# FFN input transposed by transfers on SP's queue; w_down and w_up loads reordered

**Profile.** One profiled execution on the slowest core, in us unless ns is written; L12 is line 12 of the kernel. 1 busy time (PEld: TensorE's weight loads), 2 busy tenths in 40 slices (PEclk: granted clock), 3 DMA queues, 4 the chain that ended last, 5 costly groups with the idle time before them and its releaser, 6 DMA issues.

```text
span 3283.9 us, 45875 instructions; the slowest of 8 cores (3261.5 to 3283.9 us)
## 1 busy us (share of the span) xinstructions
PE 2669.6 (81%) x14664; PEld 1367.2 (42%) x14664; DVE 1931.9 (59%) x2896; ACT 1276.3 (39%) x2099; POOL 896.9 (27%) x1041
## 2 busy tenths in 40 slices
PE   0379876478999987878578999996978767999998
PEld 0235333334444443534344544443633343444443
DVE  7945965246747464686345747562596525756744
ACT  1244135335525243232444525342413444534522
POOL 3001454212313122053322313221145321323311
PEclk9789998788999998998689999998998788999999
DMA  9446455983232235100655222243300367223241
GB/s 104 84 126 153 65 73 97 140 258 131 89 103 91 88 118 183 62 23 17 122 186 193 84 98 94 78 154 117 120 25 23 70 153 254 82 90 103 78 144 68
DMA packets 125257, 356.48 MB, mean 109 GB/s; under 512 B 12928, under 2 KB 59648, under 8 KB 109184
## 3 DMA queue, kind: packets, MB, share of 16 engines
q1 hardware_dynamic: 85488, 317.38, 31.0%
q0 software_dynamic: 39536, 36.16, 8.6%
HBM read 321.55 MB, written 86.49 MB: 124 GB/s over the span
## 4 chain that ended last, share of the span: by engine, by line
PE 49%; DVE 17%; issue 12%; ACT 9%; DMA 6%; POOL 5%; SPq 2%; another core or an unknown queue 1%; DVEq 0%; ACTq 0%; POOLq 0%
PE ph L1500 14%; PE ph L1515 11%; PE ph L1350 6%; PE ph L1475 4%; ACT big L829 4%; POOL big L622 3%; DMA big<-x 3%; PE ph L1302 3%; DVE big L1205 2%; PE ph L1271 2%; DVE big L971 2%; DMA big<-s5taps_s 2%; DVE big L1200 2%; DVE big L1136 2%; DVE big L1133 2%
## 5 line engine op out<-in xcount | busy, mean ns | idle before, releaser
L1515 PE MATMUL ph<-big 128*128 128x412 bf16 (+2 forms) x5280 | 985.9, 341 | 60.6 <-DVE big L1205 31.5
L1515 PEld LDWEIGHTS ph<-big 128*128 128x128 bf16 x5280 | 501.2, 98 | 544.4 <-issue 189.3
L829 ACT ACTIVATE big<-ph,big 128x410 f32<-128x410 f32 (+1 forms) x660 | 422.8, 688 | 461.1 <-POOL big L622 324.7
L1200 DVE SCALAR_TENSOR_TENSOR big<-ph,big 128x410 f32<-128x410 f32 (+2 forms) x660 | 405.7, 644 | 277.1 <-ACT big L829 276.2
L1350 PE MATMUL ph<-big 128*128 128x512 bf16 x1920 | 482.1, 402 | 31.3 <-DVE big L1085 31.3
L622 POOL TENSOR_TENSOR big<-big 128x410 bf16<-128x410 f32 (+2 forms) x330 | 319.0, 967 | 682.6 <-ACT big L810 682.6
L1500 PE MATMUL ph<-big 128*128 128x512 bf16 x2112 | 464.2, 383 | 16.4 <-POOL big L622 16.4
L1205 DVE SCALAR_TENSOR_TENSOR big<-ph,big 128x410 f32<-128x410 f32 (+1 forms) x660 | 391.1, 634 | 0.0
L1500 PEld LDWEIGHTS ph<-big 128*128 128x128 bf16 x2112 | 208.2, 99 | 270.7 <-issue 26.7
L1350 PEld LDWEIGHTS ph<-big 128*128 128x128 bf16 x1920 | 194.5, 102 | 254.9 <-issue 79.9
L586 POOL TENSOR_TENSOR big<-big 128x512 bf16<-128x512 f32 x96 | 131.5, 1373 | 502.7 <-DVE big L1085 502.7
(11 more groups left out here) (179 smaller groups left out, 3111.3 us busy)
## 6 DMA issues: line engine op xcount, KB each, us to landing
big<-wU_s SPq DMA_DIRECT2D x99, 1024.0 KB, 5.0
big<-x SPq DMA_DIRECT2D x96, 512.0 KB, 5.3
x_s<-big SPq DMA_DIRECT2D x48, 512.0 KB, 3.6
big<-x_s SPq DMA_DIRECT2D x48, 512.0 KB, 5.1
y<-big SPq DMA_DIRECT2D x48, 512.0 KB, 3.0
big<-wD_s SPq DMA_DIRECT2D x3, 5632.0 KB, 23.6
big<-wI_s SPq DMA_DIRECT2D x24, 512.0 KB, 3.8
big<-s5sum_s SPq DMA_DIRECT2D x6, 2048.0 KB, 11.7
```

The source lines that it names most:

```text
L829: scalar.activation(out=acc[k % 2][vg][:, 0:b - a], in_=pbf((k % 2) * 2 + vg)[:, off:off + b - a], func=AF.Identity, scale=cw[:, ch, 1:2], ...
L1200: vector.scalar_tensor_tensor(out=A_[:, lo:n], in0=pbf((k % 2) * 2 + vg)[:, off + lo - 1:off + n - 1], scalar=cw[:, vg * NCT + c, 0:1], in ...
L1515: inst = tensor.matmul(pbf((k % 2) * 2 + vg)[:, 0:z1 - z0], lhsT=wup[n % NWU][:, kt, vg, (c % 2) * 128:(c % 2 + 1) * 128], rhs=h2T[:, kt, ...
```

**Timings so far.**

| quantity | value |
|---|---|
| time, median of 3 runs | 3288.93 us (lowest 3282.47) |
| profiled execution, its own time | 3285.49 us |
| its span, slowest core (core 1) | 3283.9 us |
| spans of the 8 cores | 3261.5 to 3283.9 us |
| busy: PE, DVE, ACT, POOL | 81%, 59%, 39%, 27% of the span |
| mean granted TensorE clock, core 1 | 0.920 |
| one residual add of 128x512 (L1161), mean | 691 ns, two per tile |
| third sequence, output projection, to the first FFN matmul | 2682.9 to 2774.4 us |
| DMA in 2684 to 2770 us | 0.75 busy, 252 GB/s |

**Reference program.**

```python
x = x + jnp.concatenate([ret, ssm], axis=-1) @ w_out[i]      # output projection
h = _rms_norm(x, norm_ffn[i])
x = x + _conv_ffn(h, w_up[i], conv_w[i], conv_b[i], w_down[i])
...
def _conv_ffn(h, w_up, conv_w, conv_b, w_down):
    z = h @ w_up                                  # 1024 -> 5632 columns
    zp = jnp.pad(z, ((0, 0), (1, 1), (0, 0)))
    z = zp[:, :-2] * conv_w[0] + zp[:, 1:-1] * conv_w[1] + zp[:, 2:] * conv_w[2] + conv_b
    val, gate = jnp.split(z, 2, axis=-1)
    return (jax.nn.gelu(gate) * val) @ w_down     # 2816 -> 1024
```

**Modification.** The eight transposes of each tile leave TensorE and ScalarE's copy goes away. SP issues eight transposing transfers of 128x128 bf16 from `hbs2` to `h2T` per tile in their place (128 per sequence), between the load of one x tile and the store of an earlier x1 tile; the reuse of `hbs2` and the start of the FFN wait for them to land. The first w_up piece is loaded where w_down was, w_down behind the first three w_up pieces. In the down projection, the first token tile of a group waits for each channel tile of `aT` rather than for the last one.

```diff
 # sp_outproj
                 if i == 2:
-                    if s == 0:
-                        sync.wait_ge(*cv_dn[0])
                     sync.wait_ge(*v_mixs[s, 14])
                     sync.wait_ge(*g_mixs[s, 15])
-                    sync.dma_start(out=wdn, in_=wD.rearrange("(c p) n -> p c n", p=128)).then_inc(*l_wdn(s))
+                    load_wup(sync, s, 0, 0)
+                if 2 <= i < 16:
+                    transpose_h2(sync, s, i - 2)
                 if i >= 1:
                     sync.wait_ge(*v_x1[s, i - 1, 1])
                     sync.dma_start(out=x1_d[s, (i - 1) * 128:i * 128, :], in_=x1[(i - 1) % 3]).then_inc(*st_x1[(i - 1) % 3](s, i - 1))
+        def transpose_h2(sync, s, t):
+            sync.wait_ge(*v_hb2[s, t])
+            for kt in range(8):
+                sync.dma_start(out=h2T[:, kt, t * 128:(t + 1) * 128], in_=hbs2[t % 2][:, kt * 128:(kt + 1) * 128], transpose=True).then_inc(*l_h2T[t % 2](s, t, kt))
 # sp_ffn
-            sync.wait_ge(*v_hb2[s, 15])
-            sync.wait_ge(*p_tr2[s, 15])
+            for t in (14, 15):
+                transpose_h2(sync, s, t)
+            sync.wait_ge(*l_h2T[0][s, 14, 7])
+            sync.wait_ge(*l_h2T[1][s, 15, 7])
...
-                for cp in range(NWU):
-                    load_wup(gi, cp)
+                for cp in range(1 if gi == 0 else 0, NWU):
+                    load_wup(sync, s, gi, cp)
                 if gi == 0:
+                    if s == 0:
+                        sync.wait_ge(*cv_dn[0])
+                    sync.dma_start(out=wdn, in_=wD.rearrange("(c p) n -> p c n", p=128)).then_inc(*l_wdn(s))
 # act_outproj
-                if i >= 2:
-                    t = i - 2
-                    scalar.wait_ge(*p_tr2[s, t])
-                    scalar.activation(out=h2T[:, :, t * 128:(t + 1) * 128], in_=pbb(4 + t % 2).rearrange("p (k t) -> p k t", k=8), func=AF.Copy).then_inc(*a_h2T(s, t))
 # dve_outproj
                     if t >= 2:
-                        vector.wait_ge(*p_tr2[s, t - 2])
+                        vector.wait_ge(*l_h2T[t % 2][s, t - 2, 7])
 # pe_outproj
-                if i >= 2:
-                    t = i - 2
-                    tensor.wait_ge(*v_hb2[s, t])
-                    if t >= 2:
-                        tensor.wait_ge(*a_h2T[s, t - 2])
-                    for kt in range(8):
-                        inst = tensor.transpose(out=pbb(4 + t % 2)[:, kt * 128:(kt + 1) * 128], in_=hbs2[t % 2][:, kt * 128:(kt + 1) * 128], identity=ident)
-                    inst.then_inc(*p_tr2(s, t))
 # pe_ffn
-            tensor.wait_ge(*a_h2T[s, 15])
+            tensor.wait_ge(*l_h2T[0][s, 14, 7])
+            tensor.wait_ge(*l_h2T[1][s, 15, 7])
...
-                    if i == TILES[gi][0]:
-                        tensor.wait_ge(*g_aT[s, GROUPS[gi][-1], NCT - 1])
                     p = (i * 128) % RING
                     for c in range(NCT):
+                        if i == TILES[gi][0]:
+                            tensor.wait_ge(*g_aT[s, GROUPS[gi][-1], c])
```

More of the change, by code:

```diff
@@ L319, in emit @@
         p_op, v_x1, a_ss2, g_rs2, v_hb2 = sig("p_op"), sig("v_x1"), sig("a_ss2"), sig("g_rs2"), sig("v_hb2")
-        p_tr2, a_h2T, st_x1 = sig("p_tr2"), sig("a_h2T"), [sig("st_x1%d" % i, 16) for i in range(3)]
+        l_h2T, st_x1 = [sig("l_h2T%d" % i, 16) for i in range(2)], [sig("st_x1%d" % i, 16) for i in range(3)]
         l_wup, l_wdn, l_nfb = [sig("l_wup%d" % i, 16) for i in range(NWU)], sig("l_wdn", 16), sig("l_nfb", 16)
@@ L454, in sp_outproj, with load_wup @@
                     sync.dma_start(out=x1_d[s, (i - 1) * 128:i * 128, :], in_=x1[(i - 1) % 3]).then_inc(*st_x1[(i - 1) % 3](s, i - 1))
-        def sp_ffn(sync, s):
-            sync.wait_ge(*v_hb2[s, 15])
-            sync.wait_ge(*p_tr2[s, 15])
[L459 to L467, removed]
+        def transpose_h2(sync, s, t):
+            sync.wait_ge(*v_hb2[s, t])
+            for kt in range(8):
+                sync.dma_start(out=h2T[:, kt, t * 128:(t + 1) * 128], in_=hbs2[t % 2][:, kt * 128:(kt + 1) * 128], transpose=True).then_inc(*l_h2T[t % 2](s, t, kt))
+        def load_wup(sync, s, gi, cp):
+            n = gi * NPAIR + cp
+            if n >= NWU:
+                pg, pc = divmod(n - NWU, NPAIR)
+                sync.wait_ge(*p_z[s, GROUPS[pg][-1], pc * 2 + 1, 1])
+            elif s == 0 and n == 0:
+                sync.wait_ge(*cv_up[NPAIR - 1, 1])
+            sync.dma_start(out=wup[n % NWU].rearrange("p k v n -> p (k v n)"), in_=wU[:, cp * 4096:(cp + 1) * 4096]).then_inc(*l_wup[n % NWU](s, n))
+        def sp_ffn(sync, s):
+            for t in (14, 15):
+                transpose_h2(sync, s, t)
+            sync.wait_ge(*l_h2T[0][s, 14, 7])
+            sync.wait_ge(*l_h2T[1][s, 15, 7])
             def load_x1(i):
@@ L785, in act_outproj @@
         def act_outproj(scalar, s):
-            for i in range(18):
+            for i in range(16):
                 if i < 16:
```

**Effect.** Change in run time: +8.7%.

| | before | changed |
|---|---|---|
| time, median | 3288.93 us | 3570.55 us |
| profiled span, slowest core | 3283.9 us (core 1) | 3568.5 us (core 2) |
| spans of the 8 cores | 3261.5 to 3283.9 us | 3548.4 to 3568.5 us |
| mean granted TensorE clock of that core | 0.920 | 0.888 |

The ratio of the times is 1.0866, with a 95% interval of 1.0834 to 1.0897: the changed kernel is 8.7% slower. (Executions in which a die of the chip was disturbed are left out of the ratio.)

A forecast was written before the change was run, and what follows sets the result against it. TensorE bounds the output projection before; after the change, the x-buffer loop with SP's transposes does, 8.0 us per tile. Per sequence 66 + 4 us lost, 26 gained, 16 gained overall: 3 x (70 - 26) - 16 = +116, about 3395 us (3230 to 3590).

The forecast's parts named there:

- The bound before: Output projection of the kernel before: TensorE sets the pace where nothing disturbs it, a tile every 3.90 us.
- a stall behind the w_down load: Output projection: TensorE waits 20.3 us per sequence, 16.0 in one piece, for x tiles held up behind the w_down load.
- The gains: Waits and transposes removed from the output projection, plus an earlier down projection start: at most 124 us together.
- 26.2 us of waits: TensorE's waits per sequence for x tiles (20.3 us) and the first w_up piece (5.9 us), all taken away.
- 9.8 us of transposes: TensorE's transposes in the output projection, 16 x 0.61 us per sequence, taken away by the change.
- 16.4 us of down projection: Starting the down projection by channel tile is worth nearly all of 16.4 us over the three sequences.
- the w_up wait: TensorE's wait of 5.9 us per sequence for the first w_up piece, taken away by the change.
- The issue time: Time T of one transpose's issue on SP's queue, guessed at about 0.9 us, somewhat over twice a plain issue's 0.38.
- the forecast's own sum: Whole kernel: 3 x (70 - 26) - 16 = +116 us less a little slack, about 3395 us.
- the 4 us for the last blocks: Output projection, per sequence: some 4 us added until the last transposed blocks land.
- The rule for the pace: Output projection: the loop through two x buffers gives a tile (8.8 + 8T)/2 us, 8.0 us at the guessed T.
- The strongest way to the other side: Transposes issue at 0.1 to 0.2 us: tile near 3.6 us, time about 3180 us; chance of over 2% faster 0.20.

**Why the prediction was right or wrong.**

The direction was right, the size was not: 3395 us was forecast, a loss of 106 us, and 3570.55 us measured, a loss of 281.6 us. The main cause of the measured outcome is that each transposing transfer holds its issuing queue about 1.29 us (10.3 us for eight, start of the first to end of the last) while it moves only 32 KB. With 128 of them per sequence SP's queue is the limit of the output projection: 11.5 us per tile of 128 tokens, against 3.90 us on TensorE before, and 194.4 us from the projection's first matmul to the FFN, against 90.9 us. With the transposes alone put back on TensorE the kernel took 3197.3 us; with the same blocks transposed by one instruction per tile, which holds the queue 1.22 us, it took 3250.44 us. What failed in the forecast are two steps that belong together: the time of one issue, and the rule by which it sets the pace.

- **The bound before was right.** The forecast said that TensorE sets 3.90 us per tile, but for a stall behind the w_down load. With the transposes on TensorE and that load moved, the stall was gone and the x loads settled at 3.90 us apart.
- **The gains were about right.** It counted 26.2 us of waits and 9.8 us of transposes per sequence, and 16.4 us of down projection, 124 us in all. With the transposes kept on TensorE, which leaves out their 9.8 us, the stage became 20.7 us shorter per sequence: the stall and the w_up wait went, while the waits for the last two tiles stayed (4.3 us of the 26.2 before, 5.9 us after), which the forecast had counted as gone. Starting the down projection by channel tile was worth more than its 16.4 us of waits, 23.8 us: TensorE's matmuls behind each wait had also run at the lower clock (up to 634 ns instead of 379). All these parts were worth 88 us (3285.54 to 3197.3), where the forecast's terms for them, 3 x 26.2 + 16, give 95 us.
- **The issue time was too low.** The forecast took 0.9 us for a transpose's issue. No row of the kernel before showed it, and it was called a guess; it is 1.29 us. With it, the forecast's own sum gives (8.8 + 10.3)/2 = 9.6 us per tile, 91 us more per sequence for 66, and with the 4 us for the last blocks 3 x (95 - 26) - 16 = +191 us.
- **The rule for the pace was incomplete.** The forecast paced a tile by the loop of load, add, scaling, eight issues, store and load through two x buffers, (8.8 + 8T)/2 us. It left out that SP issues everything of a tile one after the other: 8T + 1.2 us. At T = 0.9 the two are nearly equal (8.0 and 8.4 us), and so the omission did not show; at the measured time of an issue SP's sum is 11.5 us and the loop's 9.6 us, and the larger one rules. With 11.5 us the sum is 16 x 7.6 = 122 us per sequence, 3 x (122 + 4 - 26) - 16 = +284 us; measured are 3568.5 - 3283.9 = 284.6 us between the profiled spans. That it meets to the microsecond is partly luck: the stage cost 304.2 us where the sum has 300, and the rest gave back 19.5 where it has 16. The two steps count only together: the right issue time alone moves the forecast's +116 us to +191, the right rule alone to +134, both to +284. Where one instruction per tile leaves SP idle part of the time, the loop is the larger of the two (5.0 us against 2.4 us), and the trace shows 4.88 us: the forecast's loop fits a queue that is not full, though the DMA engines were busy throughout there (share 1.04) and may hold the pace as well.
- **The strongest way to the other side** put an issue at 0.1 to 0.2 us, the tile near 3.6 us and the time at 3180 us. It did not follow from the forecast's own loop, which gives 4.8 to 5.2 us a tile at such an issue. No issue of a single block was near that: the plain copies of the same blocks held the queue 0.60 us each. One wide instruction per tile, 0.15 us per block, did turn the change into a gain of 1.2%, at the 4.88 us a tile that this loop gives and with 14.1 us of waiting for the last transposes at the end of a sequence.

The Trainium skill bears on the issue time: "VectorE: DVE Perf Modes", section "The three transpose paths", gives 1309 ns for a 128x128 bf16 transpose by DMA and 390 ns by TensorE. It does not say what the 1309 ns are the time of. This case's trace has 1.29 us from one issue to the next on SP's queue, near that figure, but 2.3 us from an issue to its landing. The runs add that the 1.2 us belongs to the instruction and not to the block, since a 128x1024 transpose held the queue 1.22 us too. One TensorE transpose took 219 ns here and eight overlapping ones 0.61 us together, so back to back they are further ahead of the DMA path than those two figures say. The Trainium skill, same page, section "Rules for kernel authors", advises TensorE for a 128x128 transpose where PSUM will do as the destination; the runs agree, with 3197.3 us on TensorE against 3250.44 and 3570.55 us by DMA.

The Trainium skill, "DMA: Bandwidth & Descriptors", section "Rules for kernel authors", says that many small transfers are to be coalesced into a large one. By that rule the eight transposes of a tile belong in one, and the runs agree: 3250.44 us with one, 3570.55 us with eight.

**What to carry to other kernels.**

Count the work of an issuing queue as that of an engine: instructions times the time each one holds it, everything on the queue added up, beside the latency loop through the buffers; the larger of the two paces the stage. For transfers that hold the queue by the instruction, make one instruction of what belongs together before moving work onto the queue. Test a change that has several parts by the parts: here three of four parts were together a gain of 2.7%, and the fourth hid it. A queue that looks idle beside a busy engine has only the gaps that its present instructions leave: 3.90 us per tile had room for two such issues, not for eight. A short wait can cost more than its length, where the engine's clock is lower behind it: three waits of 5.5 us in front of the last down projections were worth 23.8 us.

**What the runs showed of the hardware.**

- A transposing transfer holds the issuing queue 1.22 to 1.23 us (median) whether it turns 128x128 or 128x1024 bf16; to landing it took 2.3 and 3.5 us. On ScalarE's queue the median was 1.27 us.
- A plain transfer of 128x128 bf16 from on-chip memory to on-chip memory held the queue 0.60 us, half of what the transposing one did, and took the same 2.3 us (median) from issue to landing. The load of 512 KB of x held the queue only 0.38 us in the kernel before.
- Transposing transfers keep the DMA engines busy for few bytes: with one 128x1024 transpose per tile their share was 1.04 at 275 GB/s, with the transposes on TensorE 0.83 at 274 GB/s.
- With the clock down at 0.53 while TensorE waited 46.4 us for the last transposes, the FFN after it lost nothing that can be seen: it and the stages to the next output projection took 907.8 us, and 908.0 us in the kernel with the transposes on TensorE, which had no such wait.
